# Cross-attention of a hybrid encoder: 32-bit products replaced by three single-pass products of high and low parts, and the memory's norm row moved ten units later

**Profile.** The page is one execution under the profiler, slowest core; times in us unless marked ns, Lnnn a source line. Parts: engine busy times, 40 slices in busy tenths (PEclk is TensorE's granted clock), DMA queues, the critical chain, the costliest instruction groups (busy, mean ns, idle before and its releaser), DMA issues.

```text
span 1399.1 us, 22109 instructions
## 1 busy us (share of the span) xinstructions
PE 1384.9 (99%) x8179; PEld 1217.9 (87%) x8179; DVE 924.8 (66%) x1344; ACT 881.0 (63%) x1411; POOL 351.3 (25%) x177
## 2 busy tenths in 40 slices
PE   8999999999999999999999999999999999999998
PEld 8899898888888889888899998988888888888886
DVE  5568575898988455554554775768989874555533
ACT  6566677986755456555446765779776564565543
POOL 1310010111023444444414000112010244444442
PEclk9999999999999999999999999999999999999999
DMA  8665445668655556666655555555666655565663
GB/s 271 199 175 172 130 137 163 168 197 214 197 191 182 182 177 184 194 188 218 196 182 171 168 152 149 145 170 165 201 199 204 199 173 189 169 194 182 194 196 120
DMA packets 158182, 253.85 MB, mean 181 GB/s; under 512 B 12681, under 2 KB 59899, under 8 KB 157819
## 3 DMA queue, kind: packets, MB, share of 16 engines
q1 hardware_dynamic: 157347, 250.73, 58.7%
q10 hardware_dynamic: 728, 1.71, 0.3%
HBM read 250.18 MB, written 2.23 MB: 180 GB/s over the span
## 4 chain that ended last, share of the span: by engine, by line
PE 94%; ACT 3%; DVE 1%; DMA 1%; issue 0%; DVEq 0%; ACTq 0%; SPq 0%
PE PS L676 76%; PE S L676 15%; PE S L683 1%; ACT wH L1032 1%; ACT scr L1189 1%; DVE wL L1418 1%; PE S L938 1%; PE S L1002 0%; PE S L909 0%; DMA w_raw<-in_w_mem_kv_dram 0%; ACT actLf L1063 0%; PE S L881 0%; DMA regA<-in_mem_dram 0%; ACT L1189 0%; ACT L1209 0%
## 5 line engine op out<-in xcount | busy, mean ns | idle before, releaser
L1032 ACT CAST wH<-w_raw 128x1024 fp32r<-128x1024 f32 x436 | 456.1, 1049 | 445.4 <-PE PS L676 302.9
L1418 DVE TENSOR_TENSOR wL<-w_raw,wH 128x1024 fp32r<-128x1024 f32 x326 | 416.3, 1283 | 316.1 <-ACT wH L1032 297.8
L1348 POOL TENSOR_TENSOR wL<-w_raw,wH 128x1024 fp32r<-128x1024 f32 x110 | 269.1, 2447 | 404.2 <-ACT wH L1032 404.2
L676 PE MATMUL PS<-hHL,wH 128*128 128x256 f32 (+1 forms) x2016 | 313.3, 303 | 1.0 <-ACT regA L1051 1.0
L676 PEld LDWEIGHTS PS<-hHL,wH 128*128 128x128 f32 x2016 | 266.2, 190 | 12.0 <-issue 2.6
L676 PE MATMUL PS<-wH,actH 128*128 128x512 f32 x560 | 222.5, 397 | 0.0
L676 PE MATMUL PS<-wH,actL 128*128 128x512 f32 x560 | 218.4, 390 | 0.0
L676 PE MATMUL PS<-wH,hHL 128*128 128x512 f32 x768 | 200.9, 403 | 0.0
L676 PEld LDWEIGHTS PS<-wH,hHL 128*128 128x128 f32 x768 | 139.9, 188 | 33.1 <-issue 6.5
L676 PE MATMUL PS<-hHL,wL 128*128 128x256 f32 x1152 | 167.6, 283 | 0.0
L676 PEld LDWEIGHTS PS<-hHL,wL 128*128 128x128 f32 x1152 | 156.2, 191 | 6.3
(11 more groups left out here) (256 smaller groups left out, 1551.9 us busy)
## 6 DMA issues: line engine op xcount, KB each, us to landing
w_raw<-in_w_in_dram SPq DMA_DIRECT2D x192, 512.0 KB
w_raw<-in_w_ffn_in_dram SPq DMA_DIRECT2D x176, 256.0 KB
w_raw<-in_w_branch_dram SPq DMA_DIRECT2D x64, 512.0 KB
w_raw<-in_w_ffn_out_dram SPq DMA_DIRECT2D x44, 512.0 KB
w_raw<-in_w_mem_kv_dram SPq DMA_DIRECT2D x32, 512.0 KB
regA<-cs_rows SPq DMA_DIRECT2D x64, 256.0 KB, 4.9
w_raw<-in_w_out_dram SPq DMA_DIRECT2D x16, 512.0 KB
regA<-in_mem_dram SPq DMA_DIRECT2D x4, 256.0 KB, 5.7
```

The lines of the kernel that those rows point to most:

```text
L676: return nc.tensor.matmul(o, l, r, start=first, stop=last, skip_group_check=True)
L1032: nc.scalar.copy(wH[:, slot], raw[:, slot]).then_inc(h_done[slot], 1)
L1348: nc.gpsimd.tensor_tensor(wL[:, slot], raw[:, slot], wH[:, slot].bitcast(F32), ALU.subtract).then_inc(l_done[slot], 1)
L1418: v.tensor_tensor(wL[:, slot], raw[:, slot], wH[:, slot].bitcast(F32), ALU.subtract).then_inc(l_done[slot], 1)
```

**Starting point.**

- time, median of 3 (lowest, highest): 1400.9 us (1400.49, 1402.95)
- span of the profiled execution: 1399.1 us
- PE busy: 1384.9 us, 99%
- PEld busy: 1217.9 us, 87%
- DVE busy: 924.8 us, 66%
- ACT busy: 881.0 us, 63%
- POOL busy: 351.3 us, 25%

**Task.**

```python
def mem_cross_attention(q, mem_n, w_kv):
    b, m, _ = mem_n.shape
    k, v = split_cols(mem_n @ w_kv, (XA_WIDTH, XA_WIDTH))
    k = k.reshape(b, m, XA_HEADS, XA_HEAD_DIM)
    v = v.reshape(b, m, XA_HEADS, XA_HEAD_DIM)
    sc = jnp.einsum('bqhd,bkhd->bhqk', q * (XA_HEAD_DIM ** -0.5), k, preferred_element_type=jnp.float32)
    p = jax.nn.softmax(sc, axis=-1)
    o = jnp.einsum('bhqk,bkhd->bqhd', p.astype(v.dtype), v)
    return o.reshape(b, q.shape[1], XA_WIDTH)
...
for i in range(DEPTH):
    h = rms_norm(x, mix_norm_g[i])
    proj = h @ w_in[i]
    ...
    y_xa = mem_cross_attention(xa_q.reshape(b, s_len, XA_HEADS, XA_HEAD_DIM),
                               rms_norm(mem, mem_norm_g[i]), w_mem_kv[i])
```

**Modification.** Keys, values and queries are evacuated by ScalarE in 32 bits, and GpSimd then makes a high and a low part of each (`xa_parts`: copy, drain, subtraction). The attention is split as it leaves PSUM: ScalarE copies its high part, VectorE subtracts (`xa_split`). Each 32-bit product becomes three single-pass ones. The keys are no longer scaled as they are evacuated; instead the maximum of the scores is taken by an operation that also multiplies them by the norm row and writes them to SBUF, where the exponential reads them. The norm row's product moves from unit 5 to unit 15, its copy from 6 to 16. The diff, without the new semaphores' declarations:

```diff
@@ -116,11 +116,11 @@
         return FIRST_UNIT[GI[kind, b]]
 
     late = {("q", 0): 1, ("z", 0): 2, ("k", 1): 1, ("z", 2): 1, ("v", 0): 2, ("xbc", 1): 1, ("z", 3): 2}
-    put(6, "dve", "mem_row")
+    put(16, "dve", "mem_row")
     for g, (kind, b, units, _) in enumerate(GROUPS):
-        if kind == "mk":
-            put(FIRST_UNIT[g] + units + (2 if b == 0 else 1), "dve", "mk", g)
-        if kind in ("mv", "xq", "q", "k", "v", "xbc", "z", "gate0", "gate1", "gate2"):
+        if kind in ("mk", "mv", "xq"):
+            put(FIRST_UNIT[g] + units + 1, "pool", "xa_parts", g)
+        if kind in ("mk", "mv", "xq", "q", "k", "v", "xbc", "z", "gate0", "gate1", "gate2"):
             put(FIRST_UNIT[g] + units + late.get((kind, b), 0), "act", "evac", g)
 
     for i in range(7):
@@ -134,7 +134,7 @@
     put(13, "dve", "lam_sum")
     put(14, "act", "lam_exp")
     put(15, "dve", "lam_out")
-    put(5, "pe", "mem_row")
+    put(15, "pe", "mem_row")
     put(6, "act", "norm_square", 0)
     put(7, "act", "norm_square", 1)
     put(7, "dve", "norm_sum")
@@ -169,6 +169,7 @@
         put(u + 3, "dve", "xa_norm", h)
         put(u + 4, "pe", "xa_turn", h)
         put(u + 5, "act", "xa_copy", h)
+        put(u + 5, "dve", "xa_split", h)
         put(u + 6, "pe", "xa_values", h)
         put(u + 7, "act", "xa_high", h)
         put(u + 7, "dve", "xa_low", h)
@@ -314,7 +315,15 @@
         actL_t = sb("actL", 32 * T, F32R)
         raw_t = sb("w_raw", RING * UT * UC)
         wH_t, wL_t = sb("wH", RING * UT * UC, F32R), sb("wL", RING * UT * UC, F32R)
-        regA, regB, scr = sb("regA", 6144), sb("regB", 6144), sb("scr", 6400)
+        with nc.sbuf_tensor("regA", [P, 6144], F32) as regA:
+            pass
+        regAr = sb("regAr", 6144, F32R)
+        with nc.sbuf_tensor("regB", [P, 6144], F32) as regB:
+            pass
+        regBr = sb("regBr", 6144, F32R)
+        with nc.sbuf_tensor("scr", [P, 6400], F32) as scr:
+            pass
+        scrR = sb("scrR", 6400, F32R)
         dts = sb("dts", 5 * P)
         aH_t, aL_t = sb("aH", P, F32R), sb("aL", P, F32R)
         par, lp = sb("par", 3 * P), sb("lp", 192)
@@ -345,7 +354,10 @@
 
         DA_A, SSM_A, XA_A, MEM_A, MRG_A = 0, 8, 24, 24, 0
 
-        mkT, mvN, xqT = v3(actHf[:, T * (SSM_A + 8):T * (SSM_A + 16)], KT), v3(regA[:, 2048:4096], NT), v3(regA[:, 4096:6144], KT)
+        mkF, mkH, mkL = (v3(t[:, T * (SSM_A + 8):T * (SSM_A + 16)], KT) for t in (actLf, actH_t, actL_t))
+        xqF, xqH, xqL = (v3(t[:, T * DA_A:T * (DA_A + 8)], KT) for t in (actLf, actH_t, actL_t))
+        mvF, mvL = ([v3(t[:, 3072 + 1024 * i:4096 + 1024 * i], NT) for i in range(2)] for t in (regB, regBr))
+        mvH = [v3(regAr[:, 2048 + 1024 * i:3072 + 1024 * i], NT) for i in range(2)]
         BT, CT = v3(regA[:, 0:1024], SG), v3(regA[:, 1024:2048], SG)
         xsN = [v3(actHf[:, T * (SSM_A + 4 * g):T * (SSM_A + 4 * g + 4)], NT) for g in range(SG)]
         gain_rows = v3(regB[0:8, 3072:3328], DEPTH)
@@ -364,6 +376,7 @@
 
         sc = [scr[:, 1024 * i:1024 * (i + 1)] for i in range(2)]
         attT = v3(scr[:, 2048:2560], NT)
+        attH, attL = v3(scrR[:, 2048:2560], NT), v3(scrR[:, 1536:2048], NT)
         yN = [v3(actLf[:, T * (SSM_A + 12):T * (SSM_A + 16)], HALF * NT), v3(actLf[:, T * (SSM_A + 8):T * (SSM_A + 12)], HALF * NT)]
         cin = v3(scr[:, 3584:4624], 4)
 
@@ -864,14 +878,17 @@
                         ins = mm(S[0][:, P * t:P * (t + 1)], ones, mdiag[:, t, :], True, True)
                     ins.then_inc(mem_bcast, 1)
                 elif kind == "xa_scores":
-                    if i == 0:
-                        wait_evacuated(pe, lay, "xq", 1)
-                        wait_evacuated(pe, lay, "mk", 1)
+                    if i % 2 == 0:
+                        pe.wait_ge(mk_parts, 2 * lay + i // 2 + 1)
+                        pe.sem_inc(pe_pace, 1)
+                        pe.wait_ge(xq_parts, 2 * lay + i // 2 + 1)
                     take(lay, i % 2)
                     for t in range(NT):
-                        for k in range(2):
-                            ins = mm(S[i % 2][:, T * t:T * (t + 1)], xqT[:, 2 * i + k, P * t:P * (t + 1)],
-                                     mkT[:, 2 * i + k, :], k == 0, k == 1)
+                        o, q = S[i % 2][:, T * t:T * (t + 1)], slice(P * t, P * (t + 1))
+                        for k in (2 * i, 2 * i + 1):
+                            mm(o, xqH[:, k, q], mkH[:, k, :], k == 2 * i, False)
+                            mm(o, xqL[:, k, q], mkH[:, k, :], False, False)
+                            ins = mm(o, xqH[:, k, q], mkL[:, k, :], False, k == 2 * i + 1)
                     ins.then_inc(xa_sc, 1)
                 elif kind == "xa_turn":
                     take(lay, 2)
@@ -884,10 +901,15 @@
                 elif kind == "xa_values":
                     take(lay, 3)
                     pe.wait_ge(xa_copied, XH * lay + i + 1)
+                    if i % 2 == 0:
+                        pe.sem_inc(pe_pace, 1)
+                        pe.wait_ge(mv_parts, 2 * lay + i // 2 + 1)
                     for e in range(2):
+                        o, q = S[3][:, T * e:T * (e + 1)], slice(T * (i % 2) + P * e, T * (i % 2) + P * (e + 1))
                         for k in range(2):
-                            ins = mm(S[3][:, T * e:T * (e + 1)],
-                                     mvN[:, k, T * i + P * e:T * i + P * (e + 1)], attT[:, k, :], k == 0, k == 1)
+                            mm(o, mvH[i // 2][:, k, q], attH[:, k, :], k == 0, False)
+                            mm(o, mvL[i // 2][:, k, q], attH[:, k, :], False, False)
+                            ins = mm(o, mvH[i // 2][:, k, q], attL[:, k, :], False, k == 1)
                     ins.then_inc(xa_pv, 1)
                 elif kind == "da_scores":
                     half, j = i // HALF, i % HALF
@@ -1035,11 +1057,12 @@
                 kind, b = GROUPS[g][:2]
                 pair = g % 2
                 src = PS[pair]
-                if kind in ("xq", "q", "k"):
+                if kind in ("mk", "xq", "q", "k"):
                     wait_full(act, lay, g)
-                    if kind == "xq" and lay == 0 and b == 0:
-                        act.wait_ge(mem_stored, 16)
-                    dst = xqT[:, 4 * b:4 * b + 4, :] if kind == "xq" else (qT if kind == "q" else kT)[b]
+                    if kind in ("mk", "xq"):
+                        dst = (mkF if kind == "mk" else xqF)[:, 4 * b:4 * b + 4, :]
+                    else:
+                        dst = (qT if kind == "q" else kT)[b]
                     nc.scalar.copy(dst, v3(src[:, :], 4)).then_inc(psum_free[pair], 1)
                 elif kind == "v":
                     wait_full(act, lay, g)
@@ -1048,7 +1071,7 @@
                     act.wait_ge(mem_diag, lay + 1)
                     wait_full(act, lay, g)
                     for t in range(NT):
-                        ins = nc.scalar.activation(mvN[:, t, UC * b:UC * (b + 1)], src[:, UC * t:UC * (t + 1)], ACT.Copy,
+                        ins = nc.scalar.activation(mvF[b][:, t, :], src[:, UC * t:UC * (t + 1)], ACT.Copy,
                                                    scale=mr[:, t:t + 1])
                     ins.then_inc(psum_free[pair], 1)
                 elif kind == "xbc":
@@ -1170,15 +1193,12 @@
                     b = i % 2
                     act.wait_ge(xa_max, XH * lay + i + 1)
                     for t in range(NT):
-                        ins = nc.scalar.activation(sc[b][:, T * t:T * (t + 1)], S[b][:, T * t:T * (t + 1)], ACT.Exp,
-                                                   bias=nmx[b][:, t:t + 1], scale=1.0 / 16.0,
-                                                   accum_out=sm[b][:, t:t + 1])
-                    ins.then_inc(side_free[b], 1)
+                        nc.scalar.activation(sc[b][:, T * t:T * (t + 1)], sc[b][:, T * t:T * (t + 1)], ACT.Exp,
+                                             bias=nmx[b][:, t:t + 1], scale=1.0 / 16.0, accum_out=sm[b][:, t:t + 1])
                     act.drain().then_inc(xa_exp, 1)
                 elif kind == "xa_copy":
                     act.wait_ge(xa_turned, XH * lay + i + 1)
-                    nc.scalar.copy(attT, v3(S[2][:, :], 2)).then_inc(side_free[2], 1)
-                    act.drain().then_inc(xa_copied, 1)
+                    nc.scalar.copy(attH, v3(S[2][:, :], 2)).then_inc(xa_att_h, 1)
                 elif kind == "xa_high":
                     act.wait_ge(xa_pv, XH * lay + i + 1)
                     nc.scalar.copy(actH[:, XA_A + 2 * i:XA_A + 2 * i + 2, :], v3(S[3][:, :], 2)).then_inc(xa_h, 1)
@@ -1350,7 +1370,19 @@
 
             def step(lay, kind, i):
                 g, c = i // 2, i % 2
-                if kind == "da_bias":
+                if kind == "xa_parts":
+                    name, b = GROUPS[i][:2]
+                    full, high, low, done = {"mk": (mkF, mkH, mkL, mk_parts), "mv": (mvF, mvH, mvL, mv_parts),
```

(30 more changed lines are left out.)

**Effect.** The kernel needs nearly the same time, 0.45% more.

The changed kernel took 1407.18 us (median of 5, 1406.62 to 1408.15) against 1400.6 us before (median of 5, 1400.24 to 1402.95): ratio 1.0045, 95% interval 1.0034 to 1.0055. It is slower by 6.6 us; 1396.2 us was predicted.

What follows compares the result with a forecast made beforehand. TensorE was taken to bound the kernel. Cheaper products (2.3 to 3.2 us) plus the norm row's wait (about 2 us) sum to 4.3 to 5.3 us, less a little for semaphores: 1396.2 us, range 1394.3 to 1398.6.

Steps and rivals of the forecast that it cites:

- TensorE bounds the kernel, so count what leaves it: Whole kernel: the chain that ended last is 94% PE, so TensorE time removed and TensorE waits added or removed count.
- Three single-pass products save 0.14 to 0.20 us on each of 16 blocks, 2.3 to 3.2 us: Cross-attention scores and values: 1.64 us per block becomes twelve products, priced at 0.125 us (lower end) or 0.12 us (upper).
- The norm row's later place gives back its 2.1 us wait: Layer 0: ten units later the row's diagonal is ready and weights are there; about 2 us of 2.10 stay gained.
- GpSimd's pairs fit, inside the lookahead of three units: Memory stage: one pair, up to 4.9 us, per four units (about 11.7 us) beside two residues; 9.8 us in all fits.
- The other side: the pairs slow VectorE, the weight residues come late, 1404 us: Memory stage: slower pairs or slowed VectorE, about 1 us stall at each of eight pairs; slower by over 0.2%: chance 0.05.
- Slack of the split attention: Attention: ScalarE takes four evacuations of about 1 us, VectorE loses as many; the residue has a whole unit of slack.

**Why the prediction was wrong.**

**The main cause.** GpSimd's copy-and-subtract pairs hold VectorE up. While a wide 32-bit copy or subtraction of GpSimd runs, a VectorE copy within SBUF, or an operation with two operands in SBUF, that begins beside it does not end before it: a copy of 8 columns took 2.32 us beside a GpSimd subtraction of 2.35 us, and 0.16 us just ahead of it. Operations that read PSUM are not held up: in the kernel before, a 1024-column one took its usual 1.23 us beside a GpSimd subtraction of 2.52 us. So VectorE's short chains in front of TensorE came late. TensorE waited 5.1 us for the input norm in layer 0 and 2.1 and 1.9 us for the sums of dt, which another mixer needs (one wait in each layer), and behind the first two of these waits the granted clock fell (0.57 over 6.4 us, 0.86 over 12 us), some 3.6 us more: 12.8 us in all. Against them stand some 7.5 us that no longer appear: cheaper products, 4.4 us; two waits for the evacuation of the values, 1.0 us; and the norm row's wait, 2.1 us, which in effect moved into the 5.1 us. That makes 5.3 of the 6.6 us by which the kernel became slower. With all pairs cut to a few columns, every instruction left in place and the low parts of keys, values and queries left out, the kernel took 1393.4 us, ratio 0.9935 to the kernel before, where the change has 1.0045. With the keys' pairs alone cut it took 1399.2 us and the wait for the input norm was gone; with the queries' alone, 1401.1 us and the waits for the dt sums were gone.

The page "SBUF — State Buffer" of the Trainium skill, section "SBUF: two separate sides", states that the two engines share a port pair under an exclusive lock. A GpSimd operation, or a VectorE operation in a two-port mode or with two inputs in SBUF, whichever starts first, has the pair for its whole instruction, and the other blocks. The trace agrees for 32-bit copies and subtractions: VectorE's small operations end when GpSimd's do, rather than getting slower in proportion to their size, and those that read PSUM run on. The 24-column copy that began at 39.95 us ended at 42.30 us, the subtraction beside it, from 39.83 us on, at 42.27 us. It does not agree for GpSimd's 16-bit multiplication of 128x512: four VectorE operations with two inputs in SBUF, from 199.77 us on beside one of 1.65 us at 199.94 us, took 2.18 us in place of 1.83 us and were not blocked for its length.

**Point by point.**

- *TensorE bounds the kernel, so count what leaves it.* Right as far as it went: the kernel without the hold-ups was faster by 0.65%. But a TensorE that is busy for 99% of the span waits for nobody only while every chain that feeds it is early. The chain through the input norm had 2.6 us to spare (before the change VectorE's two scalings began at 40.7 us and took 1.4 us together, TensorE came at 44.7 us), the one through the dt sums 1.7 us. The prediction never looked at these.
- *Three single-pass products save 0.14 to 0.20 us on each of 16 blocks, 2.3 to 3.2 us.* Right in kind and too low: the lag against the kernel before fell by 1.67 us over six blocks of layer 0 and by 1.66 us over six of layer 1, 0.28 us a block, 4.4 us in all. For the block itself the upper end was right (1.64 us before, 1.44 us after). What the sum lacked are the sixteen single-pass products right behind a 32-bit block: they took 2.10 us before and 1.92 us once the block was single-pass. The lower end even took its price from them.
- *The norm row's later place gives back its 2.1 us wait.* Wrong in this kernel. TensorE then reached the input's turn at 41.5 us (44.7 us before), and VectorE was not ready: with the row put back, the 5.1 us wait was parted into 2.2 and 2.1 us and the kernel took 1405.1 us, 2 us less than with the row late. With the pairs narrow the wait did stay gained, and two waits of 0.5 us for the evacuation of the values with it. Weights were there, as the prediction said; the next wait was not for weights.
- *GpSimd's pairs fit, inside the lookahead of three units.* This is the step that failed. It asked whether GpSimd's own results come in time (they do: no weight residue was waited for) and put the cost of GpSimd's time to VectorE's short chains at nothing: that cost was 9.2 us of TensorE waits (5.1, 2.1 and 1.9 us) and 3.6 us of lower clock. The price, up to 4.9 us a pair, was also too high: a pair took 3.6 us (a copy of 1.05 and a subtraction of 2.44 us).
- *The other side: the pairs slow VectorE, the weight residues come late, 1404 us.* Half of it came true. VectorE was slowed, but what came late was not the residues, which have three units to spare; it was the input norm and the dt sums, which have less than one.
- *Slack of the split attention.* Right; no wait for it appears.

That it is the meeting of the two engines and not VectorE's load is shown by moving the pairs to VectorE itself: the busier engine got all the work, and the kernel took 1396.1 us, ratio 0.9958, by the ratios 12 us less than the change. A pair costs VectorE 1.9 us there; on GpSimd the queries' pair of layer 0 cost it 2.9 us. Twelve pairs are 23 us of work, and VectorE's busy time rose by 2.1 us only: the rest took the place of hold-ups.

Not settled: the kernel with narrow pairs beats the kernel before by 8.0 us (1393.36 against 1401.36 us on the same chip). Of these about 4.4 us are the products, 2.1 us the norm row's wait and 1.0 us the two waits for the evacuation of the values; a new wait of 0.8 us for a weight's cast stands against them. The other 1.3 us were not traced to a cause. Nor was it tried whether GpSimd's copy alone, without its subtraction, would hold VectorE up as much.

**What to carry to other kernels.**

Work given to GpSimd is not free because GpSimd is idle: charge each wide 32-bit elementwise operation to VectorE's work within SBUF as a hold-up of up to its full length, and ask which VectorE chain with less slack than that runs beside it. VectorE operations that read PSUM can be left out of this count. Before a GpSimd operation is added, look in the trace for short VectorE operations that take far longer than their like (here one copy of 120 columns that took 2.36 us, where it takes 0.22 us alone); they show the price. And when a wait of the bounding engine is removed, look for the next chain it will run into, since the gain is only the slack of that chain.

**What the runs showed of the hardware.**

- A VectorE operation of 2 to 24 columns within SBUF (a copy, or one with two operands) took 2.3 us when it began beside a GpSimd subtraction of 128x1024, and 0.16 us otherwise. GpSimd is held up too: its residue of 2.40 us took 3.39 and 2.99 us where VectorE was busy with residues of its own.
- VectorE operations that read PSUM took the same time beside GpSimd as alone: 1.23 us for 128x1024 beside a subtraction of 2.52 us, 0.41 us for 128x240 beside a copy of 1.05 us. So did a reciprocal of 2 columns in SBUF, 0.16 us beside a GpSimd copy of 1.18 us.
- A wait of TensorE of 5.1 us was followed by a unit mostly at the lower clock (5.0 us in place of 2.9 us). Of the waits of about 2 us some were followed by a lower clock (2.1 us in front of the first dt turn, 2.2 and 2.1 us with the norm row back at its old place) and some were not (1.9 us at the second dt turn, 2.1 us for the norm row in the kernel before).
- Sixteen single-pass products right behind a block of 32-bit products took 2.10 us, behind single-pass ones 1.92 us.
